# Seven half-size products in place of eight in the second product of two squared-relu MLPs

### What is the reference?

```python
def squared_relu_mlp(x, w_up, w_down):
    return jnp.square(jax.nn.relu(x @ w_up)) @ w_down

for i in range(DEPTH):          # DEPTH = 2
    ...
    h = layer_norm(DN_ALPHA * h + mix, ln_mix_g[i], ln_mix_b[i])
    h = layer_norm(DN_ALPHA * h + squared_relu_mlp(h, mlp_w_up[i], mlp_w_down[i]), ln_mlp_g[i], ln_mlp_b[i])
```

### What was edited?

For seven of the eight hidden blocks of both MLPs, the second product is cut into halves along tokens (256), hidden (256) and output columns (512). These 2 x 2 by 2 x 2 halves are multiplied with seven products in place of eight, by sums and differences of operands (the scheme of Winograd and Strassen). A half-size product has 12 matmuls. GpSimd makes the sums of the weights (four operations of 128 x 1,024) and of the hidden values (four of 128 x 512). The seven hidden operands and seven weight operands are then split into halves; GpSimd makes the low half of the seventh weight operand, VectorE those of the others. A bank is added to `h` by VectorE, in part more than once, as the sum in it grows: 14 additions per block. GpSimd also takes over the scale and shift of the normalized rows ahead of the MLP. The two raw buffers that hold a block's weights are held until the sums have been made.

```diff
+    def plan_fold(key, d, m, r0):
+        folds[key, d] = len(chunks)
+        slots(2, 0, 1, 3)
+        for c in range(2):
+            plan(m, r0, 4, c * 512, 512)
+        for nk in (4, 2):
+            slot_of[len(chunks)] = turn.pop(0)
+            chunks.append(([], nk, 512))
...
+        P1, P2, P6, P7, P5, P4, P3 = range(7)
+        OPERANDS = {P1: (0, 0), P2: (1, 0), P6: (1, 1), P7: (0, 0), P5: (0, 1), P4: (1, 1), P3: (1, 0)}
+        FACTORS = {P1: (0, 0), P2: (0, 2), P6: (2, 0), P7: (1, 0), P5: (3, 0), P4: (2, 2), P3: (1, 2)}
+        TO = {P1: (0, 0), P2: (0, 0), P6: (2, 0), P7: (2, 1), P5: (2, 1), P4: (2, 0), P3: (0, 1)}
+        BEHIND = {P6: P1, P5: P6, P3: P5, P4: P7}
...
# TensorE
+            def fold(key, d):
+                x = folds[key, d]
...
+                for s in range(7):
+                    part, k0 = FACTORS[s]
+                    H, L = parts(x + part)[0:2]
+                    w.wait_ge(*low_of(x + part))
+                    w.wait_ge(*s_xlow.at((key, "U", d, s)))
+                    for r in range(2):
+                        name = (key, "sum" + SUM_OF[s], d, r)
+                        if s not in BEHIND:
+                            banks.take(name, s != P2)
+                            w.wait_ge(*banks.free(name, s_act.sem))
+                        else:
+                            w.wait_ge(*s_row.at((key, "Q", d, BEHIND[s], r)))
+                        o = bank[banks.of[name]][:, :]
+                        for k in range(2):
+                            u = place_of(d, s)
+                            X, Y = UH7[:, u, k, r * P:(r + 1) * P], UL7[:, u, k, r * P:(r + 1) * P]
+                            go_on = s in BEHIND or k > 0
+                            pe.matmul(o, X, H[:, k0 + k, :], start=not go_on, stop=False, skip_group_check=s in BEHIND)
+                            pe.matmul(o, X, L[:, k0 + k, :], start=False, stop=False, skip_group_check=s in BEHIND)
+                            step = pe.matmul(o, Y, H[:, k0 + k, :], start=False, stop=k == 1, skip_group_check=s in BEHIND)
...
                 for n in range(1, 8):
                     for q in range(2):
                         gemm_T((key, "up", n, q), x_key)
                         ada_turn()
-                    down(key, n - 1, 4, False, look if n == 7 else 1)
+                    fold(key, n - 1)
...
# VectorE, one block
+                    square(n, 0)
+                    square(n, 1)
+                    weights(x)
+                    square(n, 2)
+                    weights(x + 1)
+                    square(n, 3)
+                    weights(x + 2)
+                    cur.used = x + 4
+                    if n < 7:
+                        low_half_of(n, P4)
+                        added(d, P1)
+                        low_half_of(n, P1)
+                        weights(x + 3)
+                        added(d, P2)
+                        low_half_of(n, P2)
+                        added(d, P6)
+                        added(d, P7)
+                        low_half_of(n, P7)
+                        added(d, P5)
+                        weights(x + 4)
+                        low_half_of(n, P5)
+                        added(d, P4)
+                        low_half_of(n, P6)
+                        added(d, P3)
+                        low_half_of(n, P3)
...
# GpSimd
+            def fold(key, d):
+                x = folds[key, d]
+                left, right = raw_of(x), raw_of(x + 1)
+                L0, L1, R0, R1 = left[:, 0:1024], left[:, 1024:2048], right[:, 0:1024], right[:, 1024:2048]
+                w.wait_ge(*landed(x + 1))
+                pool.tensor_tensor(R0, R1, R0, ALU.subtract).then_inc(*s_pool.up(("fold", x, 1)))
+                w.wait_ge(*landed(x))
+                w.wait_ge(*low_of(x))
+                w.wait_ge(*s_pool.at(("fold", x, 1)))
+                pool.tensor_tensor(L0, L0, R0, ALU.add).then_inc(*s_pool.up(("fold", x, 0)))
+                w.wait_ge(*s_pool.at(("fold", x, 0)))
+                pool.tensor_tensor(L1, L1, L0, ALU.subtract).then_inc(*s_pool.up(("fold", x, 2)))
+                w.wait_ge(*low_of(x + 1))
+                pool.tensor_tensor(R0, R1, L0, ALU.subtract).then_inc(*s_pool.up(("fold", x, 3)))
+                w.wait_ge(*s_pool.at(("fold", x, 3)))
+                low(x + 3)
```

More of the change, by code:

```diff
@@ L163, in reach, with up_to @@
                 ahead += 1
+        self.up_to(ahead, prepare)
+    def up_to(self, ahead, prepare):
         while self.made <= ahead and self.made < self.stop:
@@ L240, in plan_mlp @@
             if n < 8:
+                if n:
+                    slots(2, 3)
                 for q in range(2):
@@ L246, in plan_mlp @@
                         plan_ada(16 + n)
-            if n > 0:
+            if 0 < n < 8:
+                plan_fold("m%d" % (i + 1), n - 1, mlp_w_down[i], (n - 1) * 512)
+            if n == 8:
+                slots(2, 3)
                 for c in range(2):
-                    plan(mlp_w_down[i], (n - 1) * 512, 4, c * 512, 512)
+                    plan(mlp_w_down[i], 7 * 512, 4, c * 512, 512)
     wa, wb, w2 = a_w_in[0], b_w_in[0], w_in_2[0]
@@ L418, in program, with raw_of, summed_up, released @@
         lent = {i: key for i0, key in zip(mixed, ("o1", "o2", "o3")) for i in (i0 + 2, i0 + 3)}
-        pool_low = (5, 6, 7, 8, 9)
+        pool_low = (5, 6, 7, 8, 9, *(first + 3 for first in folds.values()))
         def low_of(i):
             return (s_plow if i in pool_low else s_low).at(i)
-        def landed(i):
-            return s_raw[i % NRAW], 16 * sum(len(chunks[k][0]) for k in range(i % NRAW, i + 1, NRAW))
+        fetched = [i for i, chunk in enumerate(chunks) if chunk[0]]
+        place = {i: m for m, i in enumerate(fetched)}
+        for first in folds.values():
+            place[first + 2], place[first + 3] = place[first], place[first + 1]
+        def raw_of(i):
+            return raw[:, place[i] % NRAW, :]
+        def landed(i):
+            m = place[i]
+            return s_raw[m % NRAW], 16 * sum(len(chunks[fetched[k]][0]) for k in range(m % NRAW, m + 1, NRAW))
+        fold_of = {first + part: (first, part) for first in folds.values() for part in range(4)}
+        def summed_up(i):
+            x, part = fold_of.get(i, (0, 0))
+            return s_pool.at(("fold", x, part)) if part else s_pool.at(None)
+        def released(i):
+            x, part = fold_of.get(i, (0, None))
+            return low_of(i) if part is None else low_of(x + 2 + part)
         def col(n, width):
@@ L487, in program, with quad, place_of, freed @@
         rel = [A[:, 11264 + 512 * i:11776 + 512 * i] for i in range(4)]
+        UH7, UL7 = (v[:, :, :, :].rearrange("p a f s -> p (a f s)").rearrange("p (s k q) -> p s k q", k=2, q=256) for v in (uh, ul))
+        def quad(f, i):
+            return rb[:, 2 * f:2 * f + 2, 256 * i:256 * i + 256]
+        P1, P2, P6, P7, P5, P4, P3 = range(7)
[3 more added lines that the diff above has]
+        BEHIND = {P6: P1, P5: P6, P3: P5, P4: P7}
+        SUM_OF = {P1: "1", P6: "1", P5: "1", P3: "1", P2: "2", P7: "3", P4: "3"}
+        def place_of(d, s):
+            return 7 if s == P4 and d % 2 else s
+        def freed(key, d, s):
+            back = 2 if s == P4 else 1
+            return s_gemm.at((key, "P", d - back, s, 1)) if d >= back else s_gemm.at(None)
         PB1 = [rz[:, i // 2, 512 * (i % 2):512 * (i % 2) + 512] for i in range(8)]
@@ L854, in down, with mlp @@
                 s_gemm.mark((key, "u read", n))
-            def mlp(key, x_key, look):
+            def fold(key, d):
+                x = folds[key, d]
+                for part in range(4):
+                    assert cur.take(skip) == x + part
+                for s in range(7):
[18 more added lines that the diff above has]
+                            step = pe.matmul(o, Y, H[:, k0 + k, :], start=False, stop=k == 1, skip_group_check=s in BEHIND)
+                        done = [("chunk", x + part)] if r and s in (P2, P5, P4, P3) else []
+                        step.then_inc(*s_gemm.up((key, "P", d, s, r), *done))
+                for r in range(2):
+                    banks.drop((key, "sum3", d, r))
+                    banks.drop((key, "sum1", d, r))
+                ada_sum()
+            def mlp(key, x_key):
                 for n in range(1, 8):
@@ L1010, in tensor_program @@
             cross("o1", xh, xl, 4, lambda k: s_xlow.at(("A", "o", k)), 4, False, "x1", [("m1", "up", 0, 0), ("m1", "up", 0, 1)], rows, normed("x1"))
-            mlp("m1", "x1", 3)
-            cross(("m1", "down", 7), uh[:, 1], ul[:, 1], 0, lambda f: s_xlow.at(("m1", "u", 7)), 4, True, "x2", [("qk", 0), ("qk", 1), "al"], rows, normed("x2"))
+            mlp("m1", "x1")
+            cross(("m1", "down", 7), uh[:, 0], ul[:, 0], 0, lambda f: s_xlow.at(("m1", "u", 7)), 4, True, "x2", [("qk", 0), ("qk", 1), "al"], rows, normed("x2"))
             for q in range(4):
@@ L1316, in high @@
                 n = chunks[i][1] * chunks[i][2]
```

(190 more changed lines are left out.)

34 lines of the change are left out of this document (12 added, 22 removed).

### Where does the old version spend its time?

One profiled execution on the slowest core, in us unless ns is written; L12 is line 12 of the kernel. 1 busy time (PEld: TensorE's weight loads), 2 busy tenths in 40 slices (PEclk: granted clock), 3 DMA queues, 4 the chain that ended last, 5 costly groups with the idle time before them and its releaser, 6 DMA issues.

```text
span 1860.1 us, 22821 instructions
## 1 busy us (share of the span) xinstructions
PE 1826.0 (98%) x9140; PEld 1489.7 (80%) x9140; DVE 1133.1 (61%) x1960; ACT 747.6 (40%) x1189; POOL 127.2 (7%) x124
## 2 busy tenths in 40 slices
PE   9999999999999999999999999999999999999998
PEld 7775787888888888878888888878756898888886
DVE  4987677555557578477744454787677643333338
ACT  4548342322233443554322322466466452222223
POOL 0341000000000054000000000000012000000001
PEclk9999999999999999999999999999999999999999
DMA  6221515444444122141443334222201413233221
GB/s 213 68 71 33 170 46 201 139 136 136 143 163 127 46 69 69 46 144 60 136 133 130 121 115 132 72 93 91 68 24 64 130 46 114 91 92 112 91 91 45
DMA packets 120330, 189.35 MB, mean 102 GB/s; under 512 B 7817, under 2 KB 72553, under 8 KB 117153
## 3 DMA queue, kind: packets, MB, share of 16 engines
q1 hardware_dynamic: 118688, 182.81, 29.9%
q0 software_dynamic: 1392, 4.82, 0.8%
q10 hardware_dynamic: 144, 0.26, 0.0%
HBM read 185.72 MB, written 2.16 MB: 101 GB/s over the span
## 4 chain that ended last, share of the span: by engine, by line
PE 81%; DVE 11%; ACT 5%; issue 2%; DMA 1%; POOL 0%; DVEq 0%; SPq 0%; ACTq 0%; POOLq 0%
PE bank L658 10%; PE bank L659 10%; PE bank L660 10%; PE bank L849 7%; PE bank L851 7%; PE bank L850 7%; PE bank L632 3%; PE bank L634 3%; PE bank L633 3%; PE bank L895 2%; PE bank L886 2%; PE bank L911 2%; DVE gb L2377 2%; DVE m L2375 1%; PE bank L760 1%
## 5 line engine op out<-in xcount | busy, mean ns | idle before, releaser
L2012 DVE TENSOR_TENSOR wl<-raw,wh 128x2048 fp32r<-128x2048 f32 (+1 forms) x137 | 307.9, 2252 | 192.5 <-ACT wh L1334 192.2
L1334 ACT ACTIVATE wh<-raw 128x2048 fp32r<-128x2048 f32 (+1 forms) x142 | 265.1, 1881 | 225.3 <-PE bank L851 89.1
L658 PE MATMUL bank<-xh,wh 128*128 128x512 f32 (+1 forms) x872 | 341.1, 391 | 1.0 <-DVE wl L2012 1.0
L659 PE MATMUL bank<-xh,wl 128*128 128x512 f32 (+1 forms) x872 | 340.3, 390 | 0.0
L660 PE MATMUL bank<-xl,wh 128*128 128x512 f32 (+1 forms) x872 | 340.1, 390 | 0.0
L849 PE MATMUL bank<-wh,uh 128*128 128x512 f32 x592 | 230.4, 389 | 0.7 <-DVE wl L2012 0.7
L850 PE MATMUL bank<-wl,uh 128*128 128x512 f32 x592 | 230.3, 389 | 0.0
L851 PE MATMUL bank<-wh,ul 128*128 128x512 f32 x592 | 230.3, 389 | 0.0
L658 PEld LDWEIGHTS bank<-xh,wh 128*128 128x128 f32 (+1 forms) x872 | 163.9, 188 | 38.5 <-issue 2.3
L660 PEld LDWEIGHTS bank<-xl,wh 128*128 128x128 f32 (+1 forms) x872 | 163.9, 188 | 34.7
L659 PEld LDWEIGHTS bank<-xh,wl 128*128 128x128 f32 (+1 forms) x872 | 163.9, 188 | 34.1
(11 more groups left out here) (375 smaller groups left out, 2957.5 us busy)
## 6 DMA issues: line engine op xcount, KB each, us to landing
raw<-in_mlp_w_up SPq DMA_DIRECT2D x32, 1024.0 KB, 5.9
raw<-in_mlp_w_down SPq DMA_DIRECT2D x32, 1024.0 KB, 5.1
raw<-in_w_ada SPq DMA_DIRECT2D x24, 1024.0 KB, 5.0
raw<-in_b_w_in SPq DMA_DIRECT2D x12, 1024.0 KB, 5.2
raw<-in_w_gate SPq DMA_DIRECT2D x11, 1024.0 KB, 5.3
raw<-in_w_up SPq DMA_DIRECT2D x11, 1024.0 KB, 5.4
raw<-in_w_in SPq DMA_DIRECT2D x10, 1024.0 KB, 5.1
raw<-in_w_down SPq DMA_DIRECT2D x10, 1024.0 KB, 5.0
```

The lines of the kernel that those rows point to most:

```text
L658: pe.matmul(o, H[:, k, c], xh[:, k, :], start=k == 0, stop=False)
L659: pe.matmul(o, L[:, k, c], xh[:, k, :], start=False, stop=False)
L1334: act.activation(slots[slot_of[i]][0][:, 0:n], raw[:, i % NRAW, 0:n], ACT.Copy).then_inc(*s_high.up(i))
L2012: dve.tensor_tensor(L[:, 0:n], raw[:, i % NRAW, 0:n], H[:, 0:n].bitcast(F), ALU.subtract).then_inc(*s_low.up(i))
```

### How fast was the old version?

| what | value |
| --- | --- |
| median of 3 runs (lowest, highest) | 1860.78 us (1858.11, 1861.85) |
| span of the profiled execution | 1860.1 us |
| TensorE (PE) busy | 1826.0 us (98%), 9,140 matmuls |
| VectorE (DVE) busy | 1133.1 us (61%) |
| ScalarE (ACT) busy | 747.6 us (40%) |
| GpSimd (POOL) busy | 127.2 us (7%) |
| mean granted TensorE clock | 0.997 |
| chain that ended last, share of PE | 81% |

### What happened to the run time?

The edit cost 7.4% of the run time.

The kernel with seven products took 1999.01 us (median of 4 runs, 1997.91 to 2000.29) against 1860.76 us before: a ratio of 1.0743, 95% interval 1.0728 to 1.0758. The profiled execution has a span of 1997.8 us. The matmuls did fall by 168, from 9,140 to 8,972, and yet the time rose by 138 us.

What follows compares the result with a forecast made beforehand. TensorE was taken to bound both MLPs; 37.8 us of matmuls saved against a chain 3 to 5 us late per block was summed to about 10 us lost over 14 blocks, giving 1870 us, range 1832 to 1898.

Steps and rivals of the forecast that it cites:

- What is removed: Second product of 14 hidden blocks: 12 of 96 matmuls go, 2.70 us saved per block, 37.8 us in all.
- The mechanism: In each hidden block, GpSimd and VectorE operations with both operands in SBUF take turns (1.42 us in place of 0.69 us).
- The 14 additions from PSUM: VectorE's additions per hidden block, 9.6 us, which may overlap with running GpSimd operations.
- The sum of the turns: VectorE and GpSimd taking turns cost about 40 us per hidden block, as much as TensorE's floor of 40.4 us.
- the lateness of the chain: Weight low half, GpSimd sums, rounding, low half, then the third product: 3 to 5 us late per hidden block.
- net loss: Per hidden block, lateness against 2.70 us saved: 0.5 to 1 us lost, about 10 us over 14.
- The strongest counter-case: Turns fall into VectorE's idle time, the chain's wait stays under 1 us, kernel near 1833 us; chance of faster 0.37.

### Why was the prediction right in its direction and wrong in its size?

The forecast was a slower kernel, 1870 us with a range up to 1898 us; measured were 1999.0 us. The main cause of the loss is that GpSimd's new operations read SBUF beside VectorE's operations with two SBUF operands: with memsets of about the same length in their place, which only write, the kernel took 1895.2 us, 103.9 us less. The whole way can be told in four runs. With the new sums, the seventh low half and the scale and shift on GpSimd all reduced to one column the kernel took 1835.9 us, 24.9 us less than before; with the scale and shift put back 1870.8 us (+34.9); with GpSimd writing as long as its sums last 1895.2 us (+24.4); with the real sums and low half, which read, 1999.0 us (+103.9).

- What is removed. Twelve matmuls fewer in each of 14 hidden blocks, 37.8 us, was right: at the pace of before, the matmuls of the two loops are 18.5 + 19.2 = 37.7 us less. With GpSimd's operations reduced to one column, 24.9 us of it came through; of the missing 13 us, PE's idle time in the two loops of that kernel is 6.7 + 4.6 = 11.3 us.
- The mechanism. That VectorE operations with two SBUF operands and GpSimd operations take turns was right: with GpSimd working as long but only writing, VectorE's low half of a weight chunk took 2.29 us; with GpSimd reading, it took 3.18 us in the first loop. The 14 additions from PSUM kept their 0.68 us, as forecast. The sum of the turns, about 40 us a block, was near as well: in the kernel with one-column memsets VectorE's rows with two SBUF operands are 155.3 / 7 = 22.2 us per block of the first MLP, and GpSimd's nine operations, at 2.40 and 1.28 us, are an estimated 17.1 us more.
- The step that failed: the lateness of the chain (weight sums, rounding, low halves, additions) on which PE's third product of a block waits, put at 3 to 5 us per block. PE's idle time was 64.9 / 7 = 9.3 us per block in the first MLP and 38.5 / 7 = 5.5 us in the second, 103.4 us over 14 blocks where 42 to 70 us were charged. It was an estimate set beside the sum of both engines' turns, not worked out from the order of the operations, and the turns do not spread over the block. They fell one upon another in the one part where each operation waits for the one before: in a block read from the trace five VectorE operations ahead of the third product each took 2.1 to 2.2 us longer, 10.8 us together, and of GpSimd's sums there one took 1.8 us longer and the others 0.3 to 0.6 us.
- A slip in the sum: 3 to 5 us late against 2.70 us saved is a net loss of 0.3 to 2.3 us per block, 4 to 32 us over 14, and not 0.5 to 1 us. This moves the forecast by some 8 us and is not what put it so far off.
- A term that was left out: the clock. After the idle gap the granted clock was at its lower level, 1.2 GHz; over the two loops PE was busy for 16.7 and 14.1 us longer than its matmuls take at the pace of before.
- A second term that was left out: the scale and shift of the rows moved to GpSimd ahead of both MLPs. Leaving them out, with the sums reduced to one column, gave 34.9 us (1870.8 to 1835.9 us).
- The strongest counter-case, that turns would fall into VectorE's idle time and the wait stay under 1 us, did not occur: in the block that was read VectorE had no idle time between 468.26 and 488.86 us, the stretch in which GpSimd made its weight sums and its low half.

How the 103.9 us divide is open. With one-column memsets and nearly the same amount of reading for results that nobody uses, the kernel took 1931.3 us, 60.6 us above the one without reads. In part this too is GpSimd's own lateness: ScalarE waited 67.2 us for a signal behind those reads. That in the full change each engine's delay is handed to the other is read from one block, and not shown by a run of its own.

So of +138 us, the loops give 63.1 + 33.4 us and the two stretches ahead of them 20.4 + 21.3 us, though 37.8 us of matmuls had gone. The direction did not hang on the terms left out: the idle time in the loops alone is more than the matmuls saved.

### What carries over to other kernels?

Before work is moved to GpSimd beside a busy VectorE, list which operations of either have what operands in SBUF, and lay them out in order of time on the chain that PE waits for; a sum of both engines' work over the block only says that it could fit. In this kernel a GpSimd operation in the chain was paid for twice, once for its own duration (24.4 us for all of them) and once for the turns that it and VectorE's operations take (103.9 us). Short operations on the chain grow most in proportion: a VectorE copy of 128 x 256 went from 0.29 to 2.45 us beside a GpSimd addition of 128 x 1,024. To find out which of the two is paid, put memsets of the same length, with the same waits and signals, in the operation's place.

### What did the runs show of the hardware that was not expected?

That operations with two SBUF operands would take turns with GpSimd was forecast; that GpSimd's writes would not matter was not. GpSimd memsets left VectorE alone: in the kernel with memsets of about the same length, weight low halves of 2,048 took 2.29 us on average over the 34 of the first loop, against 3.18 us in the full change. A VectorE copy with a single SBUF operand was held up too: the CAST of 128 x 256 took 2.45 us beside a GpSimd addition of 128 x 1,024 and 0.29 us without. And one idle gap of PE of 8.1 us was followed by some 3.5 us of matmuls at 0.43 us in place of 0.23 us, with a granted clock of 0.50, so this stall cost about a fifth more than its own length; over the two loops the slower clock added 30.8 us to 103.4 us of idle time.
